# Strassen feed-forward: direct accumulation into four output blocks, other buffers and another order of small work

### Which function is being tuned?

```python
# x: (1024 + 64) tokens x 1024; w_up: 1024 x 4096; w_down: 4096 x 1024; all float32
u = jax.nn.relu(rms_norm(x, lp['pre_ffn_gain']) @ lp['w_up'])
return x + rms_norm((u * u) @ lp['w_down'], lp['post_ffn_gain'])
```

### What does the change do?

The down product keeps four accumulators, `c1` and `c2` with two halves each, and adds the first Strassen product to three of them. The folds go. The buffers of its operands move, so that the first loads and splits stand inside the last up chunk, and the operand sums `make` of a chunk start in the chunk before. The squares and gains of the final norm start inside the last chunk on ScalarE and GpSimd. In the up product the order of the seven products changes, VectorE makes all operand sums of the first chunk, and relu squares read the PSUM bank as one operand.

```diff
-PARTS = [("11", "X"), ("S1", "Z"), ("S2", "Y"), ("12", "X"), ("S3", "Y"), ("S4", "Z"), ("22", "Y")]
+PARTS = [("11", "X"), ("S1", "Z"), ("S2", "Y"), ("S4", "Z"), ("S3", "Y"), ("12", "X"), ("22", "Y")]
...
-            pe.wait_ge(freed, u - 3)
+            pe.wait_ge(sq_ready, u - 3)
...
         def square_plain(u):
-            dve.wait_ge(freed, u + 1)
-            x = sq[:, u % 4, 0:plain[u][3]]
-            V.tensor_tensor(x, x, x, ALU.mult).then_inc(sq_ready, 1)
+            dve.wait_ge(relued, u + 1)
+            n = plain[u][3]
+            x = sq[:, u % 4, 0:n]
+            V.scalar_tensor_tensor(out=x, in0=g.ps[:, u % 4, 0:n], scalar=0.0, in1=x, op0=ALU.max, op1=ALU.mult
+                                   ).then_inc(sq_ready, 1)
...
+        def square_x(c):
+            dve.wait_ge(x_kept, c - PLAIN + 1)
+            x = stage_u[:, out_index(c, 2) % NST, :]
+            V.scalar_tensor_tensor(out=x, in0=g.ps[:, 3 * (c % 2), :], scalar=0.0, in1=x, op0=ALU.max, op1=ALU.mult
+                                   ).then_inc(ready, 1)
+
+        def add(dst, a, b, op, need):
+            dve.wait_ge(summed, need)
+            V.tensor_tensor(dst, a, b, op).then_inc(summed, 1)
+
+        def rest(part, src, need):
+            dve.wait_ge(s_hi, need)
+            V.tensor_tensor(part[1], src, part[0].bitcast(F32), ALU.subtract).then_inc(s_lo, 1)
...
-    rb = {"11": at("b11", block, g.ring_at), "22": at("b22", block, q1), "12": at("b12", block, q1 + 8 * KB),
-          "21": at("b21", block, q2 + 40 * KB), "t": at("bt", block, f_at + 64 * KB)}
...
+    rb = {"11": at("b11", block, g.ring_at), "12": at("b12", block, f_at + 36 * KB),
+          "22": at("b22", block, f_at + 44 * KB), "21": at("b21", block, q2 + 40 * KB),
+          "t": at("bt", block, q1 + 24 * KB)}
...
-    acc = at("acc", [P, 7, 4, HALF], f_at)
+    c1, c2 = (at(name, [P, 4, D_MODEL], f_at + offset) for name, offset in (("c1", 18 * KB), ("c2", 54 * KB)))
...
+    PLACES = [((c1, R), (c2, L), (c2, R)), ((c1, L),), ((c2, R),), ((c1, R),), ((c1, R),), ((c2, R),), ((c2, L),)]
...
-    def early(sp):
-        sp.wait_ge(up.op_lo, up.q_of(N_CH - 1, 6) + 1)
-        load_b(sp, 0, "11")
-        stored(sp, 3)
-        load_a(sp, 0, "11")
...
+    def after_store(sp, c, j):
+        if (c, j) == (N_CH - 2, 3):
+            stored(sp, 3)
+            sp.wait_ge(up.op_lo, up.q_of(N_CH - 1, 6) + 1)
+            load_a(sp, 0, "11")
+            load_b(sp, 0, "11")
+        elif (c, j) == (N_CH - 1, 0):
+            sp.wait_ge(up.prod, up.q_of(N_CH - 1, 3) + 1)
+            load_a(sp, 0, "12")
+            load_b(sp, 0, "21")
+        elif (c, j) == (N_CH - 1, 1):
+            sp.wait_ge(up.prod, up.q_of(N_CH - 1, 4) + 1)
+            load_b(sp, 0, "12")
+            load_a(sp, 0, "21")
+            load_a(sp, 0, "22")
+            load_b(sp, 0, "22")
+            for lane, count in up.late_stored():
+                sp.wait_ge(lane, count)
+            load_late(sp, 0)
...
         stored(sp, N_CH - 1)
-        sp.wait_ge(up.prod, up.q_of(N_CH - 1, 5) + 1)
-        load_a(sp, 0, "12")
-        load_b(sp, 0, "21")
-        load_b(sp, 0, "12")
-        load_b(sp, 0, "22")
...
-        def fold(dst, src):
-            G.tensor_tensor(acc[:, dst], acc[:, dst], acc[:, src], ALU.add).then_inc(folded, 1)
...
+            ps = g.ps[:, 4 * ((3 * i + (0, 0, 1, 1, 2, 2, 2)[p]) % 2) + t, :]
+            dve.wait_ge(full, 28 * i + 4 * p + t + 1)
+            for c, half in PLACES[p]:
+                dst = c[:, t, half]
+                if i == 0 and p < 2:
+                    V.tensor_copy(dst, ps).then_inc(kept, 1)
+                else:
+                    dve.wait_ge(kept, kept_by(i, p, t) - len(PLACES[p]) - 2)
+                    V.tensor_tensor(dst, dst, ps, ALU.add).then_inc(kept, 1)
...
-        MAKE_AFTER = {(0, 0): 0, (0, 1): 1, (1, 0): 2, (1, 1): 3, (1, 3): 4, (2, 0): 5, (2, 2): 6, (2, 3): 7}
-        SPLIT_AFTER = {0: 2, 1: 2, 2: 1, 3: 1, 4: 1, 5: 1, 6: 1}
...
+        MAKE_AFTER = {(1, 1): (0, 2), (1, 2): (0, 3), (1, 3): (0, 4), (2, 2): (0, 5), (3, 2): (0, 6), (3, 3): (0, 7),
+                      (5, 2): (1, 0), (6, 2): (1, 1)}
+        SPLIT_AFTER = {0: 1, 1: 0, 2: 1, 3: 1, 4: 1, 5: 1, 6: 1}
```

More of the change, by code:

```diff
@@ L2691, in u_stored, with late_stored @@
         return [(s, n) for s, n in counts if n]
-    stage.u_stored = u_stored
+    def late_stored():
+        return [(lu_out[j], 32 * len([d for d in chunks if d % 2 == j])) for j in range(2)]
+    stage.u_stored, stage.late_stored = u_stored, late_stored
     @stage.sync
@@ L2734, in _ @@
                 load_raw(c + 2)
[L2735 to L2740, removed]
+            for j in range(4):
                 store(c, j)
+                if j == 0 and c + 1 < N_CH:
+                    store_late(c + 1)
+                if c >= N_CH - 2:
+                    stage.after_store(sp, c, j)
     @stage.gpsimd
@@ L2758, in _ @@
         split_slab(g, pool, n0 + 1, SLAB)
[L2759 to L2766, removed]
+        for p in range(2):
             lo(PLAIN, p)
         square_late(PLAIN)
-        for p in range(3, 7):
+        for p in range(2, 7):
             lo(PLAIN, p)
@@ L2775, in _ @@
                 square_late(c + 1)
-                for p in range(1, 4):
+                for p in range(1, 7):
                     lo(c + 1, p)
[L2778 to L2784, removed]
+            else:
+                stage.pool_ahead(pool)
     @stage.scalar
@@ L2828, in _ @@
             act.wait_ge(done, count)
-        for u in range(4):
+        for u in range(6):
             relu_plain(u)
         round_sum(sums["S1"][0][:], v_b[:], 3)
[L2832 to L2835, removed]
+        relu_plain(6)
+        round_sum(sums["S2"][0][:], v_c[:], 6)
         hi(PLAIN, 0)
-        relu_plain(6)
+        relu_plain(7)
         hi(PLAIN, 1)
-        relu_plain(7)
         relu_plain(8)
         relu_late(PLAIN)
+        round_sum(sums["S4"][0][:], v_b[:], 8)
+        relu_plain(9)
         hi(PLAIN, 2)
-        relu_plain(9)
         hi(PLAIN, 3)
         relu_plain(10)
+        keep_turned(PLAIN)
         relu_plain(11)
-        keep_turned(PLAIN)
-        act.wait_ge(out.up_full, 12)
-        round_sum(a21[0], v_a[:], 4)
+        round_sum(a21[0], v_a[:], 5)
         for p in range(4, 7):
@@ L2865, in _ @@
                     hi(c + 1, p)
-            act.wait_ge(prod, q_of(c, 3) + 1)
-            e = out_index(c, 0)
+                keep_turned(c + 1)
+                hi(c + 1, 4)
+                hi(c + 1, 5)
+            else:
+                stage.act_ahead(act)
+            act.wait_ge(prod, q_of(c, 5) + 1)
+            e = out_index(c, 2)
             if e >= NST:
                 act.wait_ge(st_out[e % NST], 16 * (e // NST))
-            else:
-                act.wait_ge(s_lo_dve, 2)
             S.activation(stage_u[:, e % NST, :], g.ps[:, 3 * (c % 2), :], ACT.Relu).then_inc(x_kept, 1)
             if more:
-                keep_turned(c + 1)
-                for p in range(4, 7):
-                    hi(c + 1, p)
+                hi(c + 1, 6)
     @stage.tensor
@@ L2907, in _ @@
         turn_late(PLAIN)
-        pe.wait_ge(freed, len(plain))
-        first_in_bank = {"X": True, "Y": True, "Z": True}
+        pe.wait_ge(sq_ready, len(plain))
         for c in chunks:
@@ L2914, in _ @@
                 pe.wait_ge(op_lo, q + 1)
[L2915 to L2918, removed]
+                if c == PLAIN and name in ("S1", "S2", "S4", "S3"):
+                    pe.wait_ge(s_lo, p)
                 n_before = 5 * (c - PLAIN)
@@ L2990, in _ @@
             dve.wait_ge(done, count)
+        whole(v_a[:], a21)
+        square_plain(0)
+        whole(v_b[:], h_of["22"])
+        square_plain(1)
+        add(v_b[:], v_a[:], v_b[:], ALU.add, 2)
+        whole(v_c[:], h_of["11"])
+        square_plain(2)
+        add(v_a[:], v_c[:], v_a[:], ALU.subtract, 4)
+        add(v_c[:], v_b[:], v_c[:], ALU.subtract, 5)
+        square_plain(3)
         V.tensor_tensor(h_late[:], f_hi[:, :, SEQ:T_ALL].bitcast(F32), f_lo[:, :, SEQ:T_ALL].bitcast(F32), ALU.add
                         ).then_inc(late_made, 1)
[L2993 to L3004, removed]
-        square_plain(4)
-        dve.wait_ge(s_hi, 2)
-        V.tensor_tensor(sums["S2"][1][:], v_c[:], sums["S2"][0][:].bitcast(F32), ALU.subtract).then_inc(s_lo_dve, 1)
-        dve.wait_ge(s_lo_pool, 1)
-        whole(v_b[:], h_of["12"])
[L3010 to L3015, removed]
+        square_plain(4)
+        square_plain(5)
+        rest([x[:] for x in sums["S1"]], v_b[:], 1)
+        square_plain(6)
+        t_first(PLAIN)
+        rest([x[:] for x in sums["S2"]], v_c[:], 2)
+        square_plain(7)
+        dve.wait_ge(s_lo, 1)
+        whole(v_b[:], h_of["12"])
+        add(v_b[:], v_b[:], v_c[:], ALU.subtract, 7)
         square_plain(8)
@@ L3018, in _ @@
         square_plain(9)
+        rest([x[:] for x in sums["S4"]], v_b[:], 3)
         square_plain(10)
+        square_plain(11)
```

(139 more changed lines are left out.)

176 lines of the change are left out of this document (52 added, 124 removed).

### What does the profiler show before the change?

One profiled execution on the slowest core, in us unless ns is written; L12 is line 12 of the kernel. 1 busy time (PEld: TensorE's weight loads), 2 busy tenths in 40 slices (PEclk: granted clock), 3 DMA queues, 4 the chain that ended last, 5 costly groups with the idle time before them and its releaser, 6 DMA issues. The chain is left out here.

```text
span 2341.4 us, 39247 instructions
## 1 busy us (share of the span) xinstructions
PE 2201.6 (94%) x15877; PEld 1999.9 (85%) x15877; DVE 1407.4 (60%) x2093; ACT 761.8 (33%) x1487; POOL 863.2 (37%) x874
## 2 busy tenths in 40 slices
PE   6999999999999999999999999998999996999876
PEld 6998999999999889878888999987888875787755
DVE  4125699999991676255533744177454436667695
ACT  6234422222121344555534423243222221322312
POOL 3453631212322787100001211256545432433666
PEclk9999999999999999999999999999999997999987
DMA  5351222223234543532226533141332332331304
GB/s 170 111 139 56 66 84 86 98 84 100 84 102 135 179 142 103 156 113 67 62 74 200 171 109 106 40 162 65 103 111 96 101 142 70 130 122 45 131 10 153
DMA packets 234900, 250.44 MB, mean 107 GB/s; under 512 B 40200, under 2 KB 199648, under 8 KB 234720
## 3 DMA queue, kind: packets, MB, share of 16 engines
q1 hardware_dynamic: 234720, 247.93, 33.3%
HBM read 170.63 MB, written 77.25 MB: 106 GB/s over the span
## 5 line engine op out<-in xcount | busy, mean ns | idle before, releaser
L323 POOL TENSOR_TENSOR w_lo<-w_raw,w_hi 128x2048 fp32r<-128x2048 f32 (+2 forms) x42 | 178.5, 4251 | 611.5 <-ACT w_hi L316 611.5
L765 ACT ACTIVATE p_stage<-ps 128x256 f32<-128x256 f32 (+5 forms) x203 | 83.6, 414 | 517.9 <-PE ps L336 517.9
L336 PE MATMUL ps<-h_hi,w_lo 128*128 128x384 f32 (+1 forms) x768 | 250.5, 326 | 0.0
L336 PE MATMUL ps<-h_lo,w_hi 128*128 128x384 f32 (+1 forms) x768 | 250.3, 326 | 0.0
L336 PE MATMUL ps<-h_hi,w_hi 128*128 128x384 f32 (+1 forms) x768 | 250.3, 326 | 0.0
L3322 PE MATMUL ps<-dn_b_hi,dn_a_hi 128*128 128x512 f32 x448 | 181.6, 405 | 64.5 <-issue 60.8
L336 PE MATMUL ps<-w_hi,h_hi 128*128 128x256 f32 x712 | 204.0, 286 | 3.3 <-DVE h_lo L455 3.3
L336 PE MATMUL ps<-w_lo,h_hi 128*128 128x256 f32 x712 | 202.2, 284 | 0.0
L336 PE MATMUL ps<-w_hi,h_lo 128*128 128x256 f32 x712 | 202.2, 284 | 0.0
L3194 POOL TENSOR_TENSOR dn_a_lo<-dn_a,dn_a_hi 128x2048 fp32r<-128x2048 f32 x24 | 118.7, 4946 | 192.4 <-ACT dn_a_hi L3250 192.4
L3322 PE MATMUL ps<-dn_b_lo,dn_a_hi 128*128 128x512 f32 x448 | 179.6, 401 | 0.0
(11 more groups left out here) (306 smaller groups left out, 5813.8 us busy)
## 6 DMA issues: line engine op xcount, KB each, us to landing
w_raw<-in_w_in SPq DMA_DIRECT2D x34, 1024.0 KB, 5.5
w_raw<-in_w_up SPq DMA_DIRECT2D x16, 1024.0 KB, 5.5
dn_b<-in_w_down SPq DMA_DIRECT2D x16, 1024.0 KB, 5.9
dn_a<-d_u SPq DMA_DIRECT2D x16, 1024.0 KB, 7.4
d_u<-up_stage_u SPq DMA_DIRECT2D x56, 256.0 KB, 2.0
gm_gate<-d_gate SPq DMA_DIRECT2D x48, 192.0 KB, 2.5
d_gate<-gatef_stage SPq DMA_DIRECT2D x28, 192.0 KB, 2.8
gm_y_raw<-d_y SPq DMA_DIRECT2D x8, 576.0 KB, 4.4
```

The costliest lines, as they stand in the source:

```text
L323: engine.tensor_tensor(g.w_lo[:, s, 0:size], g.w_raw[:, s, 0:size], g.w_hi[:, s, 0:size].bitcast(F32), ALU.subtract).then_inc(g.w_split, 1)
L336: last = pe.matmul(out, left(a, kk), right(b, kk), start=(kk == 0 and n == 0), stop=(kk == k - 1 and n == 2))
L765: nc.scalar.activation(stage[0:r, n % NS, 0:c], g.ps[0:r, n % NB, 0:c], sl.func).then_inc(staged, 1)
```

### What were the times without the change?

| | |
|---|---|
| Median of 3 runs | 2345.01 us (2341.59 to 2347.9) |
| Profiled execution: its time / its span | 2343.47 us / 2341.4 us |
| TensorE matmul busy | 2201.6 us (94%) |
| VectorE / ScalarE / GpSimd busy | 1407.4 (60%) / 761.8 (33%) / 863.2 us (37%) |
| Mean granted TensorE clock | 0.976 |
| Strassen part of the up product, first to last matmul start | 1617.4 to 1913.7 us |
| Down product, first to last matmul start | 1917.7 to 2327.8 us |

### Faster or slower?

Faster: a run takes 3.1% less time than it did.

| | before | after |
|---|---|---|
| Median of 3 runs, us | 2345.01 | 2271.56 (2268.36 to 2273.24) |
| Ratio, 95% interval | | 0.9685 (0.9658 to 0.9712) |
| Profiled execution: time / span, us | 2343.47 / 2341.4 | 2268.36 / 2266.6 |
| TensorE busy, us | 2201.6 | 2184.4 |
| VectorE / ScalarE / GpSimd busy, us | 1407.4 / 761.8 / 863.2 | 1416.3 / 763.0 / 809.9 |

A forecast was written before the change was run, and what follows sets the result against it. TensorE was taken to set the time: of 414.1 us between last up and last down matmul, four chunks need 334 and 80 are stalls and lower clock. About 6 stay: 2345 - 74 = 2271 us, range 2259 to 2293.

The forecast's parts named there:

- The sum of the stalls: From last up to last down matmul, 414.1 us: four chunks need 334, the other 80 are stalls and lower clock.
- the term for what stays: Down product: about 6 us of the 80 stay, in the loads at the hand-over and the last chunk's norms.
- The three parts named: Down product: earlier loads and splits, sums out of the first product's evictions, and no last-chunk folds target the 80 us.
- The price of the adds: Down chunks: eight more accumulator adds each, some 0.7 us apiece on VectorE, which has about 60 us of work in 83.5.
- The danger that the prediction named: Down chunks: TensorE waits for VectorE, stalls stay and 22 us of adds come on top: 2360 us; chance of slower 0.03.
- The up product: Up product: TensorE runs through it without a break, and the new order of its products should change nothing.
- The plain part: Before up's Strassen part: squares on the path to a free bank may cost a few microseconds or return as much.
- The tail: After the last down matmul: the 13 us tail stays nearly whole.

### Why was the prediction right?

**The main cause.** The kernel went from 2345.0 to 2271.6 us because TensorE hardly waits in the down product any more: its waits there fell from 64.5 to 8.6 us, and its down matmuls took 12.4 us less, since fewer of them ran at the lower clock behind a wait. From the last up matmul to the last down matmul it took 414.1 us and takes 346.3, where undisturbed matmuls need 334. It had waited, for the most part, for VectorE's splits of the next operand (the `lo` parts that TensorE multiplies), which stood in VectorE's queue behind operand sums and norms, and these behind a load or behind GpSimd. With the new kernel's operand sums and VectorE splits alone put back at their old places, the sums ahead of the splits, it took 2303.1 us, and the stretch 29.2 us longer. With GpSimd's five additions alone put back into the last chunk, on data that nobody reads, it took 2286.6 us, 14.0 us longer in that chunk. With the first chunk's loads, all but the first two, behind the last store again, it took 2276.9 us, and the hand-over (from up's last matmul to the fourth product of the first down chunk) 9.6 us longer.

**The sum of the stalls.** The prediction counted 80 us between the two matmuls as waits and low clock, and that all but 6 would go. This step held, with the term for what stays too small: 12.3 us stayed, 67.8 went. Of the 67.8, 26.6 came at the hand-over, 9.4 in the middle chunks and 31.8 in the last chunk. The prediction put what stays on the loads at the hand-over and the last chunk's norms. It is 4.3 us ahead of the first chunk's fourth product, which waited for a sum, its rounding and the two splits behind that; 1.6 us at a lower clock behind this wait; and 6.5 us in the last chunk. There the larger wait, 3.2 us, came from small copies on VectorE that took 7.4 us beside GpSimd's work for the norm; with that work later they took 4.4 us and the wait was gone.

**The three parts named.** Early loads, sums away from the first evictions, no folds: each was shown to cost when it is undone. But they do not add up as separate terms. With the four accumulators alone in the old kernel, the last chunk gained 15.6 us, but each of the two middle chunks' starts lost 6 us, and the kernel was only 6.5 us faster (2337.8 us, ratio 0.9977). At the hand-over the old kernel waited 22.3 us before the second product; the new one waits 7.0 us there with the loads alone late, and 6.9 us with the sums and splits alone at their old places. In the old kernel the split stood behind sums of which one waited for the last load, so that it came late by both; that the two together make up the rest of the 26.6 us was not tried. The 3.7 us that the old kernel waited before the first down product are gone too, and no run tried these by themselves. In the last chunk some 9 of the 31.8 us are given back by neither GpSimd's additions nor the old places of the sums: the old kernel made the last product's split behind a norm that waited for GpSimd, and TensorE waited 8.1 us for it. This too was read from the traces and not tried.

**What it did not see.** The prediction reckoned VectorE's work as a sum, about 60 us a chunk, and did not ask what ran beside it. A sum or split of 128x2048 with both inputs in SBUF takes 2.28 us by itself and up to 6.1 beside a GpSimd operation, and that is one way in which the folds (GpSimd's additions of the accumulators) cost time. The other is GpSimd's own queue: with the five additions put back, TensorE waited 6.4 us before the second product for a split of GpSimd's, which stood behind two of them (9.3 us). The Trainium skill, in "SBUF — State Buffer", section "Who interferes with whom", says that a VectorE instruction with two SBUF inputs contends with a GpSimd instruction that reads SBUF, and, in the section "Summary: rules for kernel authors", that the second to issue is blocked until the first finishes. The traces agree: such a sum began 0.65 us after a GpSimd split and ended 2.2 us after that split's end, while adds with one input in PSUM kept to 0.7 us.

**The price of the adds.** The prediction priced eight more adds per chunk at 0.7 us each and set them against VectorE's slack, about 60 us of work in 83.5 (a figure that none of its rows shows; in 83 us of a middle chunk VectorE was busy 54.8 us before and 62.2 after). They are hidden in the new order, with the split ahead of the sums: the later chunks start without a wait. In the old order they are not: with the new kernel's sums and splits back at their old places the wait before the second product was 6.0 us, and with four accumulators alone in the old kernel 8.8 us, against 3.6. The danger that the prediction named, VectorE as the engine that TensorE waits for, was real; the order averts it, not the amount of slack.

**Up, plain part and tail.** The up product was to stay the same: it became 1.8 us longer, of which TensorE waits 1.5 us in the last chunk for a combination that stands behind down's first split. The plain part, ahead of up's Strassen part, was left open between cost and gain: it gained 6.1 us. It took 44.0 or 44.1 us in the six kernels with the new up product, against 50.1 and 51.7 in the two with the old one. With the new up product alone in the old kernel this gain was lost again, for the most part at the hand-over, and the time stayed the same (2342.3 us, ratio 1.0001). The tail was to stay nearly whole: it grew from 13.6 to 16.1 us. The early squares brought nothing: with them late the kernel took 2270.1 us, the last chunk's matmuls ended 4.1 us sooner and the tail was 4.4 us longer.

**Why the figure came out so well.** By stretches the kernel gained 67.8 us from the last up matmul to the last down matmul and 6.1 in the plain part, and lost 1.8 in up and 2.5 in the tail: 69.6 us, against 74 predicted and 73.5 between the medians. That the figure came within a microsecond is luck: the prediction overrated the down product by 6 us and left out 6 in the plain part, and 4 us more lie within the spread of executions (13 executions of the old kernel on one chip took 2336.4 to 2347.6 us).

### What carries over to other kernels?

Order a queue of small operations by need, and do not judge it by its amount of work: put what the next matmul waits for ahead of everything that can itself wait for a load or another engine. Before work goes to GpSimd because it looks idle, see which VectorE operations with two SBUF inputs run beside it, and count them at their length there; and see what of GpSimd's own work stands behind it. A part of a change that gains only when another part is in place will look worthless alone, so try parts both out of the new kernel and into the old one.

### What did the runs show of the hardware?

A split or sum of 128x2048 float32 on VectorE took 2.28 us alone and up to 6.1 us beside a GpSimd operation of 4.6 us, after whose end it ended some 2.2 us later. GpSimd's own took up to 6.7 us in place of 4.6 where a VectorE operation that was waiting went first. Adds with one operand in PSUM took 0.67 to 0.69 us in either case. A VectorE copy of 64x256 from SBUF to SBUF took 0.29 us alone, and 1.24 to 1.27 us in a row of three beside GpSimd's multiplications. A wait of 6.0 us on TensorE cost 8.4 in all, since the product behind it took 13.24 us in place of 10.92, with a granted clock of 0.83 in that stretch.
